# Seven block products in place of eight for the gate and up projections of a two-layer decoder step

### Which function is being tuned?

```python
D_FF = ((8 * D_MODEL // 3 + 255) // 256) * 256      # 2816
...
def _layer(x, pos, S0, attend, norm_attn, w_in, ..., norm_ffn, w_gate, w_up, w_down):
    h = _rmsnorm(x, norm_attn)
    z = h @ w_in
    ...                      # gated linear attention (4 heads), sliding-window attention (8 heads)
    x = x + jnp.concatenate([o_gla, o_swa.astype(x.dtype)], axis=-1) @ w_o
    h = _rmsnorm(x, norm_ffn)
    x = x + (jax.nn.silu(h @ w_gate) * (h @ w_up)) @ w_down
    return x, S, kc, vc
```

### Which lines change?

The first pair of each layer stays as it was, with the tokens in three tiles. For the ten later pairs the 1056 tokens are two halves of 528 columns (HT), and the 1024 input channels are two halves of 4 blocks (KH). The weights of a hidden tile are taken as a 2x2 matrix of blocks: a11, a12 are the two halves of the input channels of gate, a21, a22 those of up; the activations are x11, x12, x21, x22 by channel half and token half. Winograd's form of Strassen's algorithm makes gate and up for both halves of the tokens in seven products, each 128 outputs x 512 inputs x 528 tokens, run as two parts of 264 columns (PART), 4 blocks of channels and three matmuls each. The sums and differences of the weights are made by POOL for each pair (8 mixtures of 128x512), those of the activations once per layer by DVE and ACT (t1 to t4, each split in high and low), and the results are put together by DVE from eight PSUM banks. The hidden tiles are kept in the second token half of h_hi and h_lo, so the down projections read the tokens in two halves, and the middle tile of 384 is made by matmuls of 144 and 240 columns. Weights are loaded as halves of 256 KB into six raw buffers and split into a ring of six halves. Down projections go through the tiles in the order 2, 0, 1.

```diff
+HT = T // 2
+PART = HT // 2
+PARTS = HT // PART
+KH = KC // 2
+HALF = KH * P
+PRODUCTS = (("a", False, "x11"), ("b", False, "t2"), ("c", False, "t1"), ("d", False, "t3"),
+            ("a", True, "x21"), ("c", True, "x22"), ("d", True, "t4"))
+W_SLOTS = 6
+RAW = 6
+S_TILES = (2, 0, 1)
+S_ORDER = [("v", 0), ("v", 1), ("w", 0), ("w", 1), ("x", 0), ("x", 1), ("xr", 0), ("xr", 1), ("ga", 0), ("ga", 1),
+           ("sr", 0), ("sr", 1), ("cv", 0), ("cr", 0), ("cv", 1), ("cr", 1), ("p1", 0), ("p1", 1), ("lo", 0),
+           ("lo", 1), ("dv", 0), ("p0", 0), ("dv", 1), ("p0", 1), ("lo", 2), ("lo", 3)]
...
@@ POOL: weights of one pair
+            def s_weights(l, i):
...
+                for f in range(2):
+                    p = 7 * f
+                    a11 = raw_in(4 * f)
+                    slot_free(p)
+                    halves(p, a11)
+                    a21 = raw_in(4 * f + 1)
+                    mix(s3_w[:], a21, a11, ALU.subtract, False)
+                    a22 = raw_in(4 * f + 2)
+                    mix(s2_w[:], a22, s3_w[:], ALU.add)
...
+                    halves(p + 1, s2_w[:])
+                    slot_free(p + 2)
+                    mix(own(p + 2), s2_w[:], a11, ALU.add, False)
...
+                    halves(p + 3, s3_w[:])
...
+                for n in range(8, RAWS):
+                    src = raw_in(n)
+                    slot_free(n + 6)
+                    halves(n + 6, src)
...
@@ TensorE
+            def s_gate_up(l, i):
+                for f in range(2):
+                    turns = dict.fromkeys(ROLES, 0)
+                    for n, (role, goes_on, block) in enumerate(PRODUCTS):
...
+                        half_in(l, i, p)
...
+                        for s in range(PARTS):
+                            b = s_bank(role, s)
+                            s_left(pe, l, i, b, used)
+                            out = BANKS[b][:, 0:PART]
+                            for k in range(KH):
...
+                                nc.tensor.matmul(out, wh[:, ws], hi, start=k == 0 and not goes_on, stop=False,
+                                                 skip_group_check=True)
+                                nc.tensor.matmul(out, wh[:, ws], lo, start=False, stop=False, skip_group_check=True)
+                                last = nc.tensor.matmul(out, wl[:, ws], hi, start=False, stop=k == KH - 1,
+                                                        skip_group_check=True)
+                            last.then_inc(acc_full[l], 1)
+            def s_down(l, i, j, tt, d, g):
+                p = 2 * len(PRODUCTS) + 2 * j
+                half_in(l, i, p + 1)
+                s_hid(pe, hid_ready, l, i, S_HID - 2 if tt == NTT - 1 else S_HID)
...
+                for f in range(2):
...
+                    for half in range(2):
+                        lo_, hi_ = max(a, HT * half), min(z, HT * (half + 1))
+                        if lo_ >= hi_:
+                            continue
+                        out = BANKS[b][:, lo_ - a:hi_ - a]
...
+                        nc.tensor.matmul(out, wh, hh, start=first, stop=False, skip_group_check=True)
+                        nc.tensor.matmul(out, wh, hl, start=False, stop=False, skip_group_check=True)
+                        last = nc.tensor.matmul(out, wl, hh, start=False, stop=f == 1, skip_group_check=True)
...
@@ VectorE, results of the products (A, B, C, D are banks; V, W, SA, SC are in SBUF)
+                        if kind == "v":
...
+                            nc.vector.tensor_tensor(V, V, B, ALU.add).then_inc(acc_free[b], 1)
+                        elif kind == "w":
...
+                            nc.vector.tensor_tensor(W, V, C, ALU.add).then_inc(acc_free[c], 1)
+                        elif kind == "x":
...
+                            nc.vector.tensor_tensor(W, W, D, ALU.add).then_inc(acc_free[d], 1)
...
+                        elif kind == "cv":
...
+                            nc.vector.tensor_tensor(C, V, C, ALU.add).then_inc(s_mixed, 1)
+                        elif kind == "cr":
...
+                            nc.vector.tensor_tensor(C, C, r1, ALU.mult).then_inc(s_gate, 1)
+                        elif kind == "p1":
...
+                            nc.vector.tensor_tensor(s_tmp[s][:], SC, W, ALU.mult).then_inc(s_mixed, 1)
+                        elif kind == "dv":
...
+                            nc.vector.tensor_tensor(D, V, D, ALU.add).then_inc(s_mixed, 1)
+                        elif kind == "p0":
...
+                            nc.vector.tensor_tensor(s_tmp[s][:], SA, D, ALU.mult).then_inc(acc_free[d], 1)
```

More of the change, by code:

```diff
@@ L44 @@
 FF_GROUPS = 4 * NTT + KC * NTT
-UNITS = U_FF + FF_UNITS * FPAIRS
+UNITS = U_FF + FF_UNITS
+HT = T // 2
[5 more added lines that the diff above has]
+            ("a", True, "x21"), ("c", True, "x22"), ("d", True, "t4"))
+ROLES = "abcd"
+W_HALVES = 2 * len(PRODUCTS) + 4
+W_SLOTS = 6
+RAW = 6
+RAWS = 12
+RAW_USED = (3, 2, 7, 6, 10, 9, 14, 13, 15, 16, 17, 18)
+GU_GROUPS = 2 * len(PRODUCTS) * PARTS
+S_GROUPS = GU_GROUPS + KC * NTT
+S_TILES = (2, 0, 1)
+S_USED = [{"a": 4, "b": 2, "c": 4, "d": 4}[ROLES[b // PARTS]] for b in range(8)]
+S_FREES = [u + 3 for u in S_USED]
+S_LAST = [u + (4 if b < 6 else 0) for b, u in enumerate(S_USED)]
+CONV = 2 * NTT
+S_HID = 2 * 2 * PARTS
+HID = CONV + S_HID * (FPAIRS - 1)
+S_ORDER = [("v", 0), ("v", 1), ("w", 0), ("w", 1), ("x", 0), ("x", 1), ("xr", 0), ("xr", 1), ("ga", 0), ("ga", 1),
+           ("sr", 0), ("sr", 1), ("cv", 0), ("cr", 0), ("cv", 1), ("cr", 1), ("p1", 0), ("p1", 1), ("lo", 0),
+           ("lo", 1), ("dv", 0), ("p0", 0), ("dv", 1), ("p0", 1), ("lo", 2), ("lo", 3)]
+S_MIXED = [s for s in S_ORDER if s[0] in ("xr", "sr", "cv", "p1", "dv")]
+CROSS = [(k + j, stage) for k in (0, 2) for stage in range(4) for j in range(2)]
 RING = 3
@@ L135, in trees, with s_downs, rank @@
     return [("tree", n, tt, 0), ("tree", n, tt, 1)]
+def s_downs(l, i, last):
+    if last:
+        return [("s_down", l, i, j, tt, d, KC * n + 4 * j + d)
+                for n, tt in enumerate(S_TILES) for j in range(2) for d in range(4)]
+    return [("s_down", l, i, j, tt, d, 4 * NTT * j + 4 * n + d)
+            for j in range(2) for n, tt in enumerate(S_TILES) for d in range(4)]
+def rank(n, tt):
+    return S_TILES.index(tt) if n == 2 * DEPTH else tt
 def last_hidden(l):
     i, n = FPAIRS - 1, 2 * l + 2
-    steps = hidden_steps(l, i, BY_UNIT)
+    steps = [("s_gu", l, i)]
+    downs = s_downs(l, i, True)
+    first, second, third = S_TILES
@@ L143, in down @@
     def down(tt, g):
-        j, d = g // 4, g % 4
-        return [("down", l, i, j, tt, d, down_place(j, tt, d, True))]
-    last = n == 2 * DEPTH
+        return [downs[KC * S_TILES.index(tt) + g]]
+    if n < 2 * DEPTH:
+        for g in range(KC):
+            steps += down(first, g)
+        for g in range(KC):
+            steps += down(second, g) + [("h_hi", n, second, g)] + squares(n, second, [g])
+            if g > 0:
+                steps.append(("h_lo", n, second, g - 1))
+            if g == 5:
+                steps.append(("tree", n, second, 0))
+        for g in range(KC):
+            steps += down(third, g)
+            if g == 0:
+                steps.append(("h_lo", n, second, KC - 1))
+            if g == 1:
+                steps.append(("tree", n, second, 1))
+        return steps
@@ L148, in last_hidden @@
     for g in range(KC):
-        steps += down(0, g) + ([] if last else [("h_hi", n, 0, g)]) + squares(n, 0, [g])
-        if not last and g > 0:
-            steps.append(("h_lo", n, 0, g - 1))
+        steps += down(first, g) + squares(n, first, [g])
         if g == 5:
-            steps.append(("tree", n, 0, 0))
+            steps.append(("tree", n, first, 0))
     for g in range(KC):
-        steps += down(1, g)
-        if g == 0 and not last:
-            steps.append(("h_lo", n, 0, KC - 1))
+        steps += down(second, g)
@@ L158, in last_hidden @@
         if g == 1:
[L159 to L171, removed]
+            steps.append(("tree", n, first, 1))
@@ new lines, in last_hidden @@
+        if g == 3:
+            steps += [("stat", n, first), ("rstd", n, first)] + squares(n, second, range(4))
+        elif g > 3:
+            steps += squares(n, second, [g])
+    steps += down(third, 0) + [("tree", n, second, 0)] + down(third, 1) + down(third, 2) + [("tree", n, second, 1)]
+    steps += down(third, 3) + down(third, 4) + final(n, first, [0, 1]) + down(third, 5) + down(third, 6)
+    steps += final(n, first, [2, 3]) + down(third, 7) + [("stat", n, second), ("rstd", n, second)]
@@ L316, in attention @@
         steps += part("gu")[tt:tt + 1] + [("stat", n, tt), ("rstd", n, tt)]
-    steps += part("gu")[NTT:] + [s for s in gu if s[0] != "gu"]
+    steps += part("gu")[NTT:]
+    cross, seen = [("cross", l, *c) for c in CROSS], 0
+    for s in gu:
+        if s[0] == "gu":
+            seen += 1
+            if seen > 4:
+                steps += cross[:2]
+                del cross[:2]
+        else:
```

(132 more changed lines are left out.)

327 lines of the change are left out of this document (252 added, 75 removed).

### Where does the old version spend its time?

The page is one execution under the profiler, slowest core; times in us unless marked ns, Lnnn a source line. Parts: engine busy times, 40 slices in busy tenths (PEclk is TensorE's granted clock), DMA queues, the critical chain, the costliest instruction groups (busy, mean ns, idle before and its releaser), DMA issues.

```text
span 2479.9 us, 39254 instructions
## 1 busy us (share of the span) xinstructions
PE 2430.9 (98%) x15554; PEld 2337.7 (94%) x15554; DVE 1147.8 (46%) x2269; ACT 541.4 (22%) x1353; POOL 695.7 (28%) x566
## 2 busy tenths in 40 slices
PE   8999999999999999999999999999999999999997
PEld 7977889999999999999999788899999999999997
DVE  6768454433333333333567775524333333333335
ACT  4056642300000000000220666413000000000002
POOL 4312122242332332332323021133233233233231
PEclk9999999999999999999999999899999999999998
DMA  4201102111111111111131011112111111111112
GB/s 180 85 21 35 44 20 78 46 57 44 50 42 43 50 42 44 49 42 45 54 132 39 10 43 35 63 43 60 43 51 43 42 51 42 42 51 42 42 51 79
DMA packets 47235, 128.77 MB, mean 52 GB/s; under 512 B 4288, under 2 KB 21888, under 8 KB 46336
## 3 DMA queue, kind: packets, MB, share of 16 engines
q1 hardware_dynamic: 38416, 110.77, 13.5%
q10 hardware_dynamic: 8720, 16.62, 1.8%
HBM read 116.04 MB, written 13.37 MB: 52 GB/s over the span
## 4 chain that ended last, share of the span: by engine, by line
PE 95%; DVE 3%; ACT 1%; DMA 1%; issue 1%; POOL 0%; SPq 0%; DVEq 0%; ACTq 0%
PE acc L782 16%; PE acc L783 16%; PE acc L784 15%; PE pair_a L782 8%; PE pair_a L783 8%; PE pair_a L784 8%; PE single L782 3%; PE single L784 3%; PE single L783 3%; PE pair_a L899 1%; PE single L955 1%; PE pair_b L932 1%; PE pair_a L976 1%; PE pair_b L782 1%; PE pair_b L783 1%; PE pair_b L784 1%
## 5 line engine op out<-in xcount | busy, mean ns | idle before, releaser
L782 PE MATMUL acc<-h_hi,w_hi 128*128 128x384 f32 (+1 forms) x1936 | 638.0, 330 | 20.3 <-POOL w_lo L738 11.9
L783 PE MATMUL acc<-h_lo,w_hi 128*128 128x384 f32 (+1 forms) x1936 | 626.8, 324 | 0.0
L784 PE MATMUL acc<-h_hi,w_lo 128*128 128x384 f32 (+1 forms) x1936 | 625.9, 323 | 0.0
L734 POOL TENSOR_TENSOR w_hi<-w_raw,const 128x32 fp32r<-128x32 f32 x186 | 52.2, 280 | 1720.7 <-DMA w_raw<-units 1713.4
L738 POOL TENSOR_TENSOR w_lo<-w_raw,w_hi 128x1024 fp32r<-128x1024 f32 x186 | 450.1, 2420 | 15.5
L782 PEld LDWEIGHTS acc<-h_hi,w_hi 128*128 128x128 f32 x1936 | 366.4, 189 | 34.1 <-issue 12.5
L783 PEld LDWEIGHTS acc<-h_lo,w_hi 128*128 128x128 f32 x1936 | 366.9, 190 | 0.6
L784 PEld LDWEIGHTS acc<-h_hi,w_lo 128*128 128x128 f32 x1936 | 366.4, 189 | 0.0
L782 PE MATMUL pair_a<-h_hi,w_hi 128*128 128x384 f32 (+1 forms) x864 | 292.3, 338 | 2.9 <-POOL w_lo L738 2.9
L783 PE MATMUL pair_a<-h_lo,w_hi 128*128 128x384 f32 (+1 forms) x864 | 289.7, 335 | 0.0
L784 PE MATMUL pair_a<-h_hi,w_lo 128*128 128x384 f32 (+1 forms) x864 | 288.9, 334 | 0.0
(11 more groups left out here) (247 smaller groups left out, 4040.4 us busy)
## 6 DMA issues: line engine op xcount, KB each, us to landing
w_raw<-units SPq DMA_DIRECT2D x186, 512.0 KB, 3.4
park<-x ACTq DMA_DIRECT2D x2, 2112.0 KB, 6.7
x<-park ACTq DMA_DIRECT2D x2, 2112.0 KB, 8.7
y_t<-x SPq DMA_DIRECT2D x4, 768.0 KB, 3.5
rope<-tables SPq DMA_DIRECT2D x2, 1056.0 KB, 8.1
s<-state_in ACTq DMA_DIRECT2D x4, 512.0 KB, 4.8
state_s<-s SPq DMA_DIRECT2D x2, 1024.0 KB, 7.1
x<-x_t SPq DMA_DIRECT2D x2, 768.0 KB, 6.2
```

Of the source, the lines that this page charges most:

```text
L734: nc.gpsimd.tensor_tensor(w_hi[s][:, 0:SUB], w_raw[s][:, 0:SUB], c_("ones")[:, 0:SUB], ALU.mult)
L782: nc.tensor.matmul(out, wh, hi, start=first, stop=False)
L783: nc.tensor.matmul(out, wh, lo, start=False, stop=False)
L784: return nc.tensor.matmul(out, wl, hi, start=False, stop=last)
```

### How long did it take before?

| | |
|---|---|
| time, median of 3 | 2482.99 us |
| profiled execution: its time / its span | 2481.66 / 2479.9 us |
| PE (matmul) busy | 2430.9 us (98%), 15554 instructions |
| PEld (weight load) busy | 2337.7 us (94%) |
| DVE / ACT / POOL busy | 1147.8 / 541.4 / 695.7 us |
| mean granted TensorE clock | 0.992 of full speed |
| PE's share of the chain that ended last | 95% |

### What happened to the run time?

New time over old: 0.9883, so faster.

The changed kernel takes 2452.98 us (median of 4 runs, 2452.1 to 2455.94) against 2482.73 us before (median of 4 runs): a ratio of 0.9883, 95% interval 0.9871 to 0.9896. It is faster, by half of what was forecast (2422 us). The profiled executions have spans of 2479.9 us before and 2450.9 us after.

The account below looks back on a forecast made before the run. TensorE was taken as the bound, its time the number of matmuls times their pace: 2483 - 104 (matmuls) + 20 (narrow downs) + 16 (waits) + 5 (layer change, end) = 2420 us; predicted 2422 us, range 2394 to 2462.

Parts of the forecast that it names:

- The gain in gate and up: Gate and up of a pair: 14 products x 24 matmuls of 264 columns, 41.2 us against 46.5 us before.
- The price of narrow matmuls: Middle tile's down projections: 144-column matmuls at 0.067 us by width; if no closer than about 0.09 us, about 20 us back.
- The forecast's way to a slower kernel: Weight loads no closer than 0.133 us: gate and up 44.7 us, downs 27.6 us, kernel about 2555 us; chance slower 0.09.
- The wait before the downs: Between last product and first down: six dependent DVE and ACT steps, mostly hidden, 0.8 us per pair, 16 us.
- whether its weights come in time: POOL's weight halves and mixtures: 46 us of a pair's 65, kept ahead by the ring of six halves.
- The making of the activations' combinations: Extra DVE and ACT work of the change: claimed to be off the path, with no time charged.
- Start, change of layer and end: Later first tile of the next layer and wider last tile: some 5 us given back.

### Why was the forecast right in direction and too good by half?

The main cause of the measured outcome: the seven products save 105.6 us in the gate and up projections, and 47.7 us of that go back because the down projections of the middle tile of tokens are cut into matmuls of 144 and 240 columns. Matmuls that each have a 128x128 weight load of their own came no closer than 0.112 us on the mean, the distance at which the loads follow one another, so that 144 columns cost as much as 240, which take 0.11 us by their width alone. With the middle tile made by one matmul of 384 columns the kernel took 2405.3 us instead of 2453.0 us; with two of 192 columns it took 2450.3 us, each again 0.11 us after the last.

- **The gain in gate and up: right.** The forecast put gate and up of a pair of hidden tiles at 41.2 us against 46.5 us, from 336 matmuls of 264 columns at 0.122 us. The trace has 41.19 against 46.47 us, 105.6 us in twenty pairs. That it agrees to the last digit is luck: 336 x 0.122 us is 41.0 us, and the trace has 41.04 us of matmuls and 0.15 us of a wait. The number of matmuls at the pace per column of the wider ones is the right reckoning as long as the pace lies over the loads' distance, and 0.122 us lies barely over 0.112 us.
- **The price of narrow matmuls: the step that failed.** The forecast put a matmul of 144 columns at 0.067 us, or, with 20 us given back by all downs, at 0.09 us; with the 2 us that the narrow ones cost by their width, it had 22 us for them. Six matmuls, three of 144 and three of 240 columns, took 0.67 us where the pace per column gives 0.54 us and three of 384 columns take 0.52 us. Against one matmul of 384 columns that is 2.4 us per pair, and for the kernel 47.7 us: the term was too small by 26 us. The forecast said that no row showed a matmul under 288 columns on these operands. The trace of the kernel before has narrower ones on others: matmuls of 8 columns, each with a 128x128 load, 0.112 us from start to start. With 144 columns at that distance the term comes to 45 us (an estimate: 48 matmuls a pair, 0.045 us more each, twenty pairs, and the 2 us). The forecast's way to a slower kernel had the weight loads bounding the pace at 0.133 us; at 0.112 us the same bound strikes the downs and spares the products. The Trainium skill, "TensorE: Matmul & The Clock Gate", section "LDWEIGHTS (loading the stationary operand)", puts a load at its columns divided by 1.2, in nanoseconds: an estimate of 107 ns for the 128 columns here. The distance between loads in the trace, 0.11 us, is near it; the duration of a load in its row, 0.19 us, is not.
- **The wait before the downs: right in size by luck, wrong in cause.** The forecast gave 0.8 us per pair to the length of a chain of six steps on DVE and ACT, 16 us in all. With POOL held still for that stretch, and nothing left out, the down stage shrank by 0.78 us and the kernel took 2440.9 us, 12.1 us less, with the chain unchanged. The last two low parts of the hidden tile took 2.43 us together beside POOL and 0.43 us each without it. POOL was counted only for whether its weights come in time, which they do; that its instructions slow DVE's was not in the forecast. The Trainium skill, "SBUF — State Buffer", section "Who interferes with whom", says that a DVE instruction with two SBUF inputs contends with a GpSimd instruction that reads SBUF; the trace agrees: beside POOL such DVE instructions took 1.2 us on the path, and one of the same width with an operand in PSUM took 0.43 us.
- **The first changed pair of each layer: not in the forecast.** The making of the activations' combinations was held to be off the path. The last of them held ACT, ACT held a bank, and TensorE stood 4.4 us; then it ran at 1.2 GHz (granted clock 0.50) for some 5 us, with 264 columns in 0.22 us. Gate and up of that pair took 48.1 and 48.3 us in place of 41.2, 14.0 us in the two layers. With the combination replaced by a short copy the kernel took 2443.1 us, 9.9 us less, and the clock stayed up; a new wait of 1.5 us came in its place. POOL was busy for 4.3 us of the 4.4 us wait, and whether it slowed these sums of DVE too was not tested.
- **Start, change of layer and end:** 5 us were forecast. The spans leave 6.1 us outside the looped stages, of which the narrow matmuls of the two last pairs, already counted, are 2 x 2.4 = 4.8 us; one or two us are left.

Summed: the terms of the forecast came to 2420 us. 26 us too little for the narrow matmuls and 14 us for the first pairs, less 4 us too much for the waits and some 3 us too much for start and end, make 33 us, the distance to 2453 us. The range (2394 to 2462 us) held the time. With all three losses taken away at once the kernel took 2378.3 us, and a looped pair 64.3 us against 69.7 us before. That kernel reads other tokens in the middle tile and leaves the fourth combination out, so the time is the price of the losses and not one to be had; holding POOL still is the one of the three edits that changes nothing in what is computed.

### What carries over to other kernels?

A saving in matmul columns counts only as long as each matmul, with a weight load of its own, has enough columns to cover the load; before halving a tile, look at the distance of weight loads in the trace and at every other stage that reads the same tiles, as here the downs paid for a layout chosen for gate and up. Narrow matmuls elsewhere in the trace can show that distance before anything is changed, as those of 8 columns do here. Work moved to an engine with idle time isn't free when it reads SBUF beside a neighbour on the path that reads both of its operands from there, as POOL did beside DVE here: hold it off the few microseconds in which the chain passes through. And a one-time step between a prologue and a loop is on the path when an engine that frees the banks of the loop's first products stands in line for it; to put it behind them was not tried here.

### What did the runs show that was not expected?

Loads of 128x128 float32 weights last 0.19 us each and yet follow one another every 0.11 us, so the duration in the row says little of the pace; 8 columns as well as six of 144 and 240, or of 192, ran at 0.112 us on the mean. After an idle time of 4.4 us TensorE's granted clock was 0.50 for the next 5.2 us; the waits of 0.5 us before the downs left it at 1.00. DVE instructions of 264 columns with both operands in SBUF took 0.43 us alone and 1.2 us each, the mean of two, beside POOL.
